# Softmax attention in steps of two heads: score matmuls that alternate between halves of the partitions, exponential and reciprocal in place

**Trace summary.** How to read it: one execution, slowest core, us unless ns; L and a number is a source line. 1 busy time by engine, 2 the same in 40 slices (tenths; PEclk the granted TensorE clock), 3 DMA queues, 4 the chain that set the end, 5 groups by cost and what they waited for, 6 DMA issues and landing times. The chain is left out here.

```text
span 4744.7 us, 58234 instructions
## 1 busy us (share of the span) xinstructions
PE 3992.4 (84%) x20895; PEld 2891.1 (61%) x20895; DVE 2951.7 (62%) x6036; ACT 1989.0 (42%) x4530; POOL 987.2 (21%) x914
## 2 busy tenths in 40 slices
PE   7895897777777777796877777899989999999999
PEld 3685663223232232396632222789989988998899
DVE  7646556676666666566766665546566574565565
ACT  7635323333333333454333333544434353444453
POOL 0004114444444444203244443000010003000000
PEclk9997999999999999998999999989999998999999
DMA  9420149999999999631699999315534540254244
GB/s 371 168 89 1 54 178 421 421 421 418 413 415 413 414 415 415 261 131 39 256 421 422 419 412 410 111 54 171 160 99 147 162 147 18 77 168 148 81 152 151
DMA packets 205745, 1143.73 MB, mean 241 GB/s; under 512 B 24064, under 2 KB 25600, under 8 KB 106640
## 3 DMA queue, kind: packets, MB, share of 16 engines
q0 software_dynamic: 110592, 805.36, 41.1%
q1 hardware_dynamic: 94864, 334.65, 21.5%
HBM read 1138.87 MB, written 1.05 MB: 240 GB/s over the span
## 5 line engine op out<-in xcount | busy, mean ns | idle before, releaser
L1396 PE MATMUL bank<-rows,diag 128*128 128x512 f32 x2304 | 1080.8, 614 | 375.6 <-ACT diag L1455 375.6
L416 PE MATMUL bank<-x_high,w_high 128*128 128x272 f32 (+3 forms) x3560 | 1105.9, 311 | 20.5 <-DVE x_low L501 18.7
L416 PE MATMUL bank<-x_high,w_low 128*128 128x272 f32 (+3 forms) x3560 | 1086.3, 305 | 0.0
L416 PE MATMUL bank<-x_low,w_high 128*128 128x272 f32 (+3 forms) x3560 | 1084.2, 305 | 0.0
L1396 PEld LDWEIGHTS bank<-rows,diag 128*128 128x128 f32 x2304 | 422.4, 193 | 1027.4 <-ACT diag L1455 594.7
L1502 DVE CUSTOM_DVE_ANT_0 junk<-rows,hT 128x1024 f32<-128x1024 f32 x576 | 705.4, 1225 | 410.2 <-DMA rows<-in_peer_uv,expert 406.0
L443 ACT CAST w_high<-ring 128x1024 fp32r<-128x1024 f32 (+2 forms) x541 | 554.9, 1029 | 872.5 <-PE bank L416 859.4
L486 DVE TENSOR_TENSOR w_low<-ring,w_high 128x1024 fp32r<-128x1024 f32 (+2 forms) x541 | 647.3, 1198 | 334.5 <-ACT w_high L443 333.1
L1352 POOL DMA_INDIRECT rows<-in_peer_uv,expert x576 | 614.4, 1067 | 1108.8 <-PE bank L1396 806.7
L416 PEld LDWEIGHTS bank<-x_high,w_high 128*128 128x128 f32 (+1 forms) x3560 | 675.6, 190 | 64.0 <-DVE x_low L501 23.1
L416 PEld LDWEIGHTS bank<-x_low,w_high 128*128 128x128 f32 (+1 forms) x3560 | 676.6, 190 | 22.8
(11 more groups left out here) (399 smaller groups left out, 4794.7 us busy)
## 6 DMA issues: line engine op xcount, KB each, us to landing
ring<-in_w_gate_up SPq DMA_DIRECT2D x176, 512.0 KB, 3.5
ring<-in_w_mod SPq DMA_DIRECT2D x96, 512.0 KB, 5.5
ring<-in_w_in SPq DMA_DIRECT2D x64, 512.0 KB, 3.5
ring<-in_fox_w_in SPq DMA_DIRECT2D x64, 512.0 KB, 3.5
ring<-in_w_down SPq DMA_DIRECT2D x64, 512.0 KB, 3.5
ring<-in_peer_wq SPq DMA_DIRECT2D x32, 512.0 KB, 3.5
ring<-in_gdn_w_in SPq DMA_DIRECT2D x32, 512.0 KB, 3.5
ring<-in_w_down SPq DMA_DIRECT2D x32, 384.0 KB, 3.7
```

The source lines that it names most:

```text
L416: last = pe.matmul(k.bank[c % outs_banks][0:m, 0:nt], w[:, slot, cols], xx[:, t, t0:t0 + nt], start=(t == 0 and n_pass == 0), stop=(t == K ...
L1396: last = pe.matmul(k.bank[2 * (i % 2) + half][:, :], diag[:, n % 4, :], slot(n)[:, D + half * 512:D + (half + 1) * 512], start=(e == 0), s ...
```

**Timings so far.**

- time, median of 3 runs: 4742.59 us (4739.91 to 4749.9)
- span of the profiled execution: 4744.7 us
- busy: TensorE, its weight loads: 3992.4 us (84%), 2891.1 us (61%)
- busy: VectorE, ScalarE, GpSimd: 2951.7 (62%), 1989.0 (42%), 987.2 us (21%)
- 3141 to 3177 us, inside the first attention stage: TensorE, VectorE, ScalarE busy: 35.00, 20.20, 19.64 us of 36

**Task.**

```python
def fox_attend(q, cq, qpos, k, v, ck, kpos):
    s = jnp.einsum('bqhd,bkhd->bhqk', q, k).astype(jnp.float32)
    bias = cq[..., :, None] - ck[..., None, :]
    mask = kpos[None, :] <= qpos[:, None]
    s = jnp.where(mask, s + bias, -jnp.inf)
    p = jax.nn.softmax(s, axis=-1)
    return jnp.einsum('bhqk,bkhd->bqhd', p.astype(v.dtype), v)
...
    o = o * jax.nn.sigmoid(gate)
```

**Modification.** A step is now a "pair" of heads: one in partitions 0 to 63, one in 64 to 127. Its score matmuls alternate between the two halves, each half with a bank of its own, and a stage has 4 x (1 + 2) = 12 steps. Score banks alternate by step (0, 1 and 2, 3); the turned heads of a step go to banks 4 and 5, one set instead of two; mixes go to banks 6 and 7. The masked scores are written to `pr` and the exponential works there in place (`sc` is gone); the reciprocal overwrites `total` (`inv` is gone). The orders of steps on the engines (n, n - 2, n - 3) stay. The matmuls that only keep TensorE busy at the start are 6 after each of two steps instead of 4 after each of four.

```diff
-        steps += [("last", g)] + [("head", 4 * g + j) for j in range(4)]
+        steps += [("last", g), ("pair", 2 * g), ("pair", 2 * g + 1)]
...
+        def score_bank(n, r):
+            return k.bank[2 * (n % 2) + r]
+        def turn_bank(r):
+            return k.bank[4 + r]
+        def mix_bank(pair):
+            return k.bank[6 + pair % 2]
...
         def score(pe, n):
-            if n >= 3:
-                pe.wait_ge(s.lowest, n - 2)
+            if n >= 2:
+                pe.wait_ge(s.lowest, rows_to[n - 1])
...
             for t0, nk in ((0, P), (P, 2 * P)):
                 for i, (qq, kx) in enumerate(((q_high, k_high), (q_high, k_low), (q_low, k_high))):
-                    pe.matmul(out, qq[own, h // 2, t0:t0 + P], kx[own, h // 2, 0:nk], start=(i == 0), stop=False)
-                last = pe.matmul(out, pick[own, h:h + 1].broadcast_to([DK_FOX, P]), c_rows[own, 0:nk], start=False, stop=True)
+                    for r, own in enumerate(halves_of):
+                        pe.matmul(score_bank(n, r)[:, t0:t0 + nk], qq[own, h, t0:t0 + P], kx[own, h, 0:nk], start=(i == 0), stop=False)
+                for r, own in enumerate(halves_of):
+                    last = pe.matmul(score_bank(n, r)[:, t0:t0 + nk], pick[own, 2 * h + r:2 * h + r + 1].broadcast_to([DK_FOX, P]),
+                                     c_rows[own, 0:nk], start=False, stop=True)
...
         def turn(pe, n):
-            pe.wait_ge(s.normed, n + 1)
-            if n >= 2:
-                pe.wait_ge(s.copied, n - 1)
+            if n >= 1:
+                pe.wait_ge(s.copied, rows_to[n])
+            for r in range(rows_of[n]):
+                pe.wait_ge(s.normed, rows_to[n] + r + 1)
...
         def mix(pe, n):
+            for r, own in enumerate(halves_of):
+                pe.matmul(bank[own, 0:2 * P], vv(0, r), t[:, r, 0:2 * P], start=True, stop=False)
+            for r, own in enumerate(halves_of):
+                pe.matmul(bank[own, P:2 * P], vv(1, r), t[:, r, 2 * P:3 * P], start=False, stop=True)
             for j in range(3):
+                for r, own in enumerate(halves_of):
+                    at = j * P + 32 * ((2 * pair + r) % 4)
+                    last = pe.matmul(bank[own, 2 * P:T2], vv(j, r), pL[0:nk, (pair // 2) % 2, at:at + META], start=(j == 0), stop=(j == 2))
...
         # ScalarE
-                    act.wait_ge(s.lowest, n + 1)
-                    if n >= 3:
-                        act.wait_ge(s.turned, n - 2)
-                    for i, (cols, _) in enumerate(parts(n)):
-                        last = act.activation(pr[:, b, cols], sc[:, b, cols], ACT.Exp, scale=-1.0, bias=least[:, b, i:i + 1],
-                                              accum_out=total[:, b, i:i + 1])
+                    for r in range(rows_of[n]):
+                        act.wait_ge(s.lowest, rows_to[n] + r + 1)
+                        for i, (cols, _) in enumerate(parts(n)):
+                            last = act.activation(pr[:, b, r, cols], pr[:, b, r, cols], ACT.Exp, scale=-1.0, bias=least[:, b, 2 * r + i:2 * r + i + 1],
+                                                  accum_out=total[:, b, 2 * r + i:2 * r + i + 1])
```

More of the change, by code:

```diff
@@ L1715, in fox_attention @@
     for g in range(4):
-        steps += [("last", g)] + [("head", 4 * g + j) for j in range(4)]
+        steps += [("last", g), ("pair", 2 * g), ("pair", 2 * g + 1)]
     NS = len(steps)
-    heads_to = [sum(kind == "head" for kind, _ in steps[:n + 1]) for n in range(NS)]
-    lasts_to = [sum(kind == "last" for kind, _ in steps[:n + 1]) for n in range(NS)]
+    rows_of = [1 if kind == "last" else 2 for kind, _ in steps]
+    rows_to = [sum(rows_of[:n]) for n in range(NS + 1)]
     with ExitStack() as es, stage(k, "attention", "cleared ends_high ends_low high low rows scored lowest exped rcp normed turned copied mixed gated") as (block, s):
@@ L1726, in fox_attention @@
         pick_last = sbuf(k, es, "pick_last", [P, 4 * P], F32R)
-        sc = sbuf(k, es, "sc", [P, 3, 384])
-        pr = sbuf(k, es, "pr", [P, 3, 384])
-        pT = sbuf(k, es, "pT", [P, 2, 384])
+        pr = sbuf(k, es, "pr", [P, 3, 2, 384])
+        pT = sbuf(k, es, "pT", [P, 2, 2, 384])
         pL = sbuf(k, es, "pL", [P, 2, 384])
-        least = sbuf(k, es, "least", [P, 3, 2])
-        total = sbuf(k, es, "total", [P, 3, 2])
-        inv = sbuf(k, es, "inv", [P, 3, 2])
+        least = sbuf(k, es, "least", [P, 3, 4])
+        total = sbuf(k, es, "total", [P, 3, 4])
+        halves_of = (slice(0, DK_FOX), slice(DK_FOX, P))
+        def score_bank(n, r):
[4 more added lines that the diff above has]
+            return k.bank[6 + pair % 2]
         def parts(n):
-            if steps[n][0] == "head":
+            if steps[n][0] == "pair":
                 return [(slice(0, 128), 256), (slice(128, 384), 128)]
@@ L1753, in score @@
             kind, h = steps[n]
-            bank = k.bank[n % 3]
-            if n >= 3:
-                pe.wait_ge(s.lowest, n - 2)
+            if n >= 2:
+                pe.wait_ge(s.lowest, rows_to[n - 1])
             if kind == "last":
+                bank = score_bank(n, 0)
                 pe.wait_ge(s.low, 4 * (h + 1))
@@ L1767, in score @@
                 return
-            own = slice((h % 2) * DK_FOX, (h % 2 + 1) * DK_FOX)
             for t0, nk in ((0, P), (P, 2 * P)):
-                out = bank[:, t0:t0 + nk]
                 for i, (qq, kx) in enumerate(((q_high, k_high), (q_high, k_low), (q_low, k_high))):
-                    pe.matmul(out, qq[own, h // 2, t0:t0 + P], kx[own, h // 2, 0:nk], start=(i == 0), stop=False)
-                last = pe.matmul(out, pick[own, h:h + 1].broadcast_to([DK_FOX, P]), c_rows[own, 0:nk], start=False, stop=True)
+                    for r, own in enumerate(halves_of):
[3 more added lines that the diff above has]
+                                     c_rows[own, 0:nk], start=False, stop=True)
             last.then_inc(s.scored, 1)
@@ L1788, in mix @@
+            for r in range(rows_of[n]):
+                pe.wait_ge(s.normed, rows_to[n] + r + 1)
+                for j, k0 in enumerate((0, 128, 256)):
+                    nk = P if kind == "pair" else TILES2[j][1]
+                    last = pe.transpose(turn_bank(r)[0:nk, j * P:(j + 1) * P], pr[:, n % 3, r, k0:k0 + nk], k.ident)
+                last.then_inc(s.turned, 1)
         def mix(pe, n):
-            kind, h = steps[n]
+            kind, pair = steps[n]
             if kind == "last":
@@ L1791, in mix @@
                 return
[L1792 to L1800, removed]
+            pe.wait_ge(s.copied, rows_to[n + 1])
@@ new lines, in mix @@
+            if pair >= 2:
+                pe.wait_ge(s.gated, pair - 1)
+            bank = mix_bank(pair)
+            vv = lambda j, r: v[0:TILES2[j][1], j, (2 * pair + r) * DK_FOX:(2 * pair + r + 1) * DK_FOX]
+            t = pT[:, pair % 2, :, :]
+            for r, own in enumerate(halves_of):
+                pe.matmul(bank[own, 0:2 * P], vv(0, r), t[:, r, 0:2 * P], start=True, stop=False)
+            for r, own in enumerate(halves_of):
+                pe.matmul(bank[own, P:2 * P], vv(1, r), t[:, r, 2 * P:3 * P], start=False, stop=True)
@@ L1801, in mix @@
             for j in range(3):
                 nk = TILES2[j][1]
-                at = j * P + 32 * (h % 4)
-                last = pe.matmul(bank[lo:lo + DK_FOX, 2 * P:T2], vv(j), pL[0:nk, (h // 4) % 2, at:at + META], start=(j == 0), stop=(j == 2))
+                for r, own in enumerate(halves_of):
+                    at = j * P + 32 * ((2 * pair + r) % 4)
+                    last = pe.matmul(bank[own, 2 * P:T2], vv(j, r), pL[0:nk, (pair // 2) % 2, at:at + META], start=(j == 0), stop=(j == 2))
@@ L1813, in _ @@
                     score(pe, n)
-                if 1 <= n <= 4:
-                    fill(k, pe, 4, BANKS - 1)
+                if 1 <= n <= 2:
+                    fill(k, pe, 6, BANKS - 1)
                 if 2 <= n < NS + 2:
@@ L1845, in _ @@
                     if n >= 3:
[L1846 to L1856, removed]
+                        dve.wait_ge(s.turned, rows_to[n - 2])
+                    for r in range(rows_of[n]):
+                        for i, (cols, mask) in enumerate(parts(n)):
+                            if mask is None:
+                                allowed = k.const("causal_last")
+                            else:
+                                allowed = k.causal[:, mask:mask + cols.stop - cols.start]
+                            last = dve.tensor_tensor_reduce(pr[:, b, r, cols], score_bank(n, r)[:, cols], allowed, 1.0, -NEG, ALU.add, ALU.min,
+                                                            least[:, b, 2 * r + i:2 * r + i + 1])
+                        last.then_inc(s.lowest, 1)
+                if n < NS and n % 3 in (1, 2) and n // 3 < 3:
+                    make_low(2 * (n // 3) + 1 + n % 3)
                 if 1 <= n <= NS:
@@ L1859, in _ @@
                     b = m % 3
```

(41 more changed lines are left out.)

**Predicted.** TensorE was taken to set the pace in the attention stages' head loop. Sixteen pairs x 1.05 = 17 us saved, about 5 given back by group-closing steps, fill and drain, net -12 us: 4731 us, 4714 to 4748 with 80%.

**Effect.** The edit saved 0.79% of the run time.

The kernel with pairs takes 4705.57 us (4703.25 to 4709.13, 4 runs) against 4745.62 us (4739.91 to 4749.9, 4 runs) for the kernel before: ratio 0.9921, 95% interval 0.9909 to 0.9933. It is faster by 40 us; the forecast was 4731 with 4714 to 4748. The profiled execution has a span of 4707.3 us against 4744.7.

The account below looks back on a forecast made before the run.

Parts of the forecast that it names:

- with full overlap its scores take 1.11 instead of 2.22, and a pair about 4.1: Head loop on TensorE: if both heads' score matmuls fully overlap, a pair falls from 5.56 to about 4.1 us.
- two pairs at 1.05 us less than before: Head loop of both attention stages: about 4.5 us expected per pair, saving 1.05 each, 17 us over sixteen pairs.
- Scores of a pair in the time of one head's: TensorE's score matmuls: the full-overlap bound, a pair's sixteen taking 1.11 us instead of 2.22; whether they overlap was unknown.
- Fewer hand-overs, about 0.4 us a pair: TensorE: score, turn and mix alternate once per pair, not per head; without overlap this alone saves about 0.4 of 5.56 us.
- ScalarE's copy comes to hold the turn: A pair's turned bank is written only after the previous one is copied, behind four exponentials; about 4.5 us per pair expected.
- ScalarE needs 2 x 1.74 = 3.5 us a pair, 4.3 with the casts: ScalarE in the head loop: two exponentials, two accumulator reads and a copy per head, 1.74 us, set a pair's need.
- Fill and drain give back about 5: Attention stages: group-closing steps and the longer fill and drain of a two-head pipeline cost back about 5 of 17 us.
- The way to the other side, a clock that falls because TensorE waits: TensorE waits for copies, its clock falls to 0.66: 35 us lost without overlap, 4778 us; slower by over 0.2% had 0.13.

**Why the prediction was wrong.**

The side was right, the size was not: 4731 us, with 4714 to 4748, was forecast, 4705.57 was measured. The main cause of the gain is that TensorE runs the matmuls of two heads at once, those of the scores in the two halves of its rows and those of the mix in the two halves of its columns. With the same clock at the stages' starts, pairs with this overlap took 4696.89 us and single heads 4731.91, a difference of 35 us; pairs whose two heads were kept apart on TensorE, by order and by one small matmul over all rows between their scores (0.32 us each, 5 us in all), took 4737.29, no gain over the kernel before (ratio 0.9993, 0.9976 to 1.001). Two terms of the prediction made the pair too long: the mix, counted as if it could not overlap, and ScalarE's need, put 1 us too high.

- **Step "with full overlap its scores take 1.11 instead of 2.22, and a pair about 4.1": failed.** It let the scores overlap and left the mix at twice 1.19 us, although the change alternates the mix between two halves of the output partitions as well. The mix of a pair takes 1.21 us. With the mix alone put back head by head, a group of four heads (at full clock, from the scores of one "last" step to those of the next) takes 10.9 us. The prediction's own sum, two pairs at 1.05 us less than before off a group of 13.1, is 11.0; with the mix overlapped it is 9.0 to 9.2. The missed term is 1.8 us a group, 14 us over eight groups.
- **Scores of a pair in the time of one head's, the end of its bounds that it went by: right.** Where nothing holds the turn behind them they take 1.11 to 1.12 us in pairs and twice 1.12 when a full-height matmul stands between the two heads. The Trainium skill, "TensorEngine Tiling (Array Packing)", section "Tiling Modes", says that tiles operate independently and that different ones load weights and multiply in parallel; this case's trace agrees, for tiles of 64 rows (16 score matmuls in the time of 8) and of 64 columns (12 records of the last mix matmuls in 0.58 us, 6 in 0.57).
- **Fewer hand-overs, about 0.4 us a pair: right, by subtraction.** Pairs without overlap had a group of 12.9 us; less 2 x 0.32 for the small matmuls that kept the heads apart that is about 12.3, 0.8 a group below single heads.
- **ScalarE's copy comes to hold the turn: right in kind.** TensorE waited 3.5 us for copies in about three groups, 0.6 us a pair. But that was put on top of a pair that was too long: 4.1 less 1.2 for the mix and with 0.6 for the wait is 3.5 us, and a group of 9.1 leaves about that for each of its pairs, once 13.1 - 4 x 2.78 = 2.0 us for the "last" step are taken off (both are estimates).
- **Step "ScalarE needs 2 x 1.74 = 3.5 us a pair, 4.3 with the casts": failed.** It adds up mean durations of instructions that overlap in time. By the starts in the trace of the kernel before, in the rows below this list, two exponentials with their reads take 3160.88 - 3159.99 = 0.89 us and not 1.28, two casts 0.61; with copies of 0.47 a pair needs 3.3 us. In the kernel after, a pair's exponentials, casts and copies ran from 4450.35 to 4453.58 us, 3.23. With 4.3 the pair would have stayed near 4.5 even with the mix overlapped, so that the sum came to 11.0 and the kernel with the mix put back to 10.9 does not bear this term out.
- **Fill and drain give back about 5: not seen.** Eight groups by 13.1 - 9.1 = 4.0 are 32 us, and with equal time at the half clock (7 us each, both kernels with the extra matmuls at the start of a stage) the two stages were 32.4 us shorter.
- **The way to the other side, a clock that falls because TensorE waits: did not come.** In the steady part of the kernel after, 3141 to 3161 us, TensorE was busy 16.29 of 20 us and the granted clock was 1.00, the level of 2.4 GHz. In the profiled executions the time at the half level (1.2 GHz) in and behind the stages even fell, from 48 to 17 us. Extra matmuls that keep TensorE busy at the starts of the stages gave single heads 12 us and pairs 9, so across the kernels the clock accounts for a few microseconds of the 40 and not for the rest. In the profiled executions much of what the stages gained by it was given back in two stretches of unchanged code, 4.5 and 5.7 us longer at a lower granted clock (0.91 and 0.87 instead of 0.96 and 0.90).

ScalarE in the kernel before, one head and two casts (start us, us, engine, line, operation, tiles, shapes, count, idle before):

```profile
3159.99 0.40 ACT L1895 ACTIVATE pr<-sc,least 128x128 f32<-128x128 f32 x1 [1.84 <-DVE least L1852]
3160.30 0.19 ACT L1895 ACTIVATION_READ_ACCUMULATOR pr<-sc,least 128x1 f32 x1
3160.39 0.49 ACT L1895 ACTIVATE pr<-sc,least 128x256 f32<-128x256 f32 x1
...
3160.88 0.39 ACT L1875 CAST q_high<-q 128x256 fp32r<-128x256 f32 x1
...
3161.49 0.47 ACT L1908 COPY pT<-bank 128x384 f32<-128x384 f32 x1
```

The read starts before the exponential ahead of it ends, and the next exponential before the read ends.

Why the clock falls where it does, and in which executions, these runs leave open.

**What to carry to other kernels.**

Where a matmul uses only half of the rows or half of the output partitions, put a partner on the other half next to it: here both kinds ran two at a time, at no cost for the one (a mix of two heads took 1.21 us, of one 1.19). Count every group of matmuls that a reordering sets side by side, not only the one that the change is named for. A loop that TensorE bounded then meets the next limit at once, here ScalarE's copies, so read that engine's slack before pricing the rest, and take its need from the starts of its instructions: a sum of mean durations counts overlapping time twice.

**What was not expected of the hardware.**

Matmuls on different halves of the rows need not be neighbours in the program to run at once. With the scores of a pair written head by head, eight and eight, the second head's first four ran together with the first head's last four, and the pair took 1.62 us instead of twice 1.12. The Trainium skill, "TensorE: Matmul & The Clock Gate", section "Part 3: Packing small matmuls — row/col tiling", says that matmuls start and end strictly in program order; the records of this run show otherwise for two halves of the rows, and the shorter total goes with them. In the mix, whose halves are columns, no such thing showed: written head by head a pair's mix took 2.40 us, twice that of one head. Why the two differ is not shown.

A gap of TensorE was costly far beyond its length. Windows of the kernel of single heads at the start of its first attention stage (stretch, length, busy us and instructions of TensorE, its weight loads, VectorE, ScalarE and GpSimd, then TensorE's granted clock as a share of 2.4 GHz, DMA share, GB/s):

```profile
3120.00:3123.00 3.00, 1.51 (x14) 1.31 (x12) 2.27 (x8) 2.80 (x10) 0.07 (x1) 1.00 0.01 3
3123.00:3126.00 3.00, 2.10 (x11) 1.78 (x11) 1.39 (x5) 1.08 (x5) 0.00 (x0) 0.86 0.00 0
3126.00:3129.00 3.00, 3.00 (x14) 2.76 (x13) 1.08 (x6) 1.42 (x7) 0.00 (x0) 0.50 0.00 0
```

TensorE was busy for 1.51 and then 2.10 of 3 us, the clock fell to 0.50, which is 1.2 GHz, and in all 13.6 us at the start of this stage ran at that level. With 15 more matmuls ahead of and in that gap the clock was 1.00 from 3119 to 3139 us, and with the same at the second stage the kernel took 12 us less (4731.91 us).
